# Weight buffers and stationary operands of a two-layer transformer kernel moved to multiples of 1024 bytes in a partition

**Profiler page.** One profiled execution on the slowest core, in us unless ns is written; L12 is line 12 of the kernel. 1 busy time (PEld: TensorE's weight loads), 2 busy tenths in 40 slices (PEclk: granted clock), 3 DMA queues, 4 the chain that ended last, 5 costly groups with the idle time before them and its releaser, 6 DMA issues.

```text
span 1517.4 us, 19396 instructions
## 1 busy us (share of the span) xinstructions
PE 1492.7 (98%) x6950; PEld 1231.5 (81%) x6950; DVE 1167.6 (77%) x963; ACT 946.3 (62%) x835; POOL 37.4 (2%) x69
## 2 busy tenths in 40 slices
PE   7999999999999999999999999999999999999997
PEld 5888888888888888888888888888888888888885
DVE  4565455555565688898898898888889888889886
ACT  5435434434434477777767777776777776777774
POOL 2002000000010000000000000000000000000000
PEclk9969999999996999999999999999999999999999
DMA  9726555555530389999989999999999998999993
GB/s 342 223 82 186 183 192 193 180 182 164 185 108 29 111 318 379 363 338 388 375 304 373 373 339 367 384 329 346 378 363 340 385 374 300 374 379 342 371 381 115
DMA packets 217452, 433.78 MB, mean 286 GB/s; under 512 B 7000, under 2 KB 9296, under 8 KB 217280
## 3 DMA queue, kind: packets, MB, share of 16 engines
q1 hardware_dynamic: 215360, 426.40, 78.7%
q0 software_dynamic: 2048, 6.78, 2.0%
HBM read 432.11 MB, written 1.05 MB: 285 GB/s over the span
## 4 chain that ended last, share of the span: by engine, by line
PE 94%; DMA 3%; DVE 2%; ACT 1%; issue 0%; SPq 0%; DVEq 0%
PE bank L374 28%; PE bank L376 28%; PE bank L375 27%; DMA raw<-in_w_in 3%; PE bank L1471 2%; PE bank L1356 1%; PE bank L1424 1%; DVE wlo L341 1%; PE bank L1299 1%; PE bank L1367 1%; PE bank L1392 0%; PE bank L1574 0%; PE bank L1575 0%; PE bank L1562 0%; PE bank L1563 0%
## 5 line engine op out<-in xcount | busy, mean ns | idle before, releaser
L341 DVE TENSOR_TENSOR wlo<-raw,whi 128x2048 fp32r<-128x2048 f32 (+1 forms) x404 | 922.0, 2286 | 219.5 <-ACT whi L336 219.0
L336 ACT ACTIVATE whi<-raw 128x2048 fp32r<-128x2048 f32 (+1 forms) x404 | 773.4, 1916 | 418.3 <-PE bank L376 406.0
L374 PE MATMUL bank<-whi,xTh 128*128 128x512 f32 (+1 forms) x1360 | 534.9, 393 | 6.2 <-issue 3.6
L376 PE MATMUL bank<-whi,xTl 128*128 128x512 f32 (+1 forms) x1360 | 527.6, 388 | 0.0
L375 PE MATMUL bank<-wlo,xTh 128*128 128x512 f32 (+1 forms) x1360 | 526.4, 387 | 0.0
L374 PEld LDWEIGHTS bank<-whi,xTh 128*128 128x128 f32 x1360 | 256.1, 188 | 60.9 <-DVE wlo L341 6.0
L376 PEld LDWEIGHTS bank<-whi,xTl 128*128 128x128 f32 x1360 | 255.8, 188 | 53.3
L375 PEld LDWEIGHTS bank<-wlo,xTh 128*128 128x128 f32 x1360 | 256.3, 188 | 49.5
L374 PE MATMUL bank<-whi,gTh 128*128 128x512 f32 x544 | 215.6, 396 | 0.0
L375 PE MATMUL bank<-wlo,gTh 128*128 128x512 f32 x544 | 214.9, 395 | 0.0
L376 PE MATMUL bank<-whi,gTl 128*128 128x512 f32 x544 | 214.5, 394 | 0.0
(11 more groups left out here) (212 smaller groups left out, 670.1 us busy)
## 6 DMA issues: line engine op xcount, KB each, us to landing
raw<-in_expert_w SPq DMA_DIRECT2D x336, 1024.0 KB, 6.1
raw<-in_ffn_w SPq DMA_DIRECT2D x42, 1024.0 KB, 5.0
raw<-in_w_in SPq DMA_DIRECT2D x16, 1024.0 KB, 5.5
raw<-in_w_out SPq DMA_DIRECT2D x8, 1024.0 KB, 8.0
big<-in_cmp_w POOLq DMA_DIRECT2D x4, 1024.0 KB, 10.2
ct<-in_consts SPq DMA_DIRECT2D x1, 1370.0 KB, 15.8
raw<-in_w_in SPq DMA_DIRECT2D x2, 560.0 KB, 18.4
x<-in_x SPq DMA_DIRECT2D x1, 1024.0 KB, 4.9
```

The costliest lines, as they stand in the source:

```text
L336: nc.scalar.activation(u.hi[:, 0:n], u.raw[:, 0:n], ACT.Copy).then_inc(s_hi, 1)
L341: nc.vector.tensor_tensor(u.lo[:, 0:n], u.raw[:, 0:n], u.hi[:, 0:n].bitcast(F32), ALU.subtract).then_inc(s_lo, 1)
L374: nc.tensor.matmul(o, xh, wh, start=start, stop=False)
L376: return nc.tensor.matmul(o, xl, wh, start=False, stop=stop)
```

**Timings so far.**

- median of 3 runs: 1511.08 us (1507.88 to 1514.66)
- profiled execution, its own time: 1519.16 us
- span in the profile: 1517.4 us
- TensorE matmul busy: 1492.7 us (98%)
- TensorE weight load busy: 1231.5 us (81%)
- VectorE busy: 1167.6 us (77%)
- ScalarE busy: 946.3 us (62%)
- mean granted TensorE clock: 0.979
- HBM traffic: 433.78 MB, mean 286 GB/s

**Reference program.**

```python
def swiglu(x, w1, w3, w2):
    return (jax.nn.silu(x @ w1) * (x @ w3)) @ w2

def moe_swiglu(x, router, w1, w3, w2):
    logits = (x @ router).astype(jnp.float32)
    top_v, top_i = lax.top_k(logits, TOP_K)
    top_w = jax.nn.softmax(top_v, axis=-1)
    gate = jnp.sum(jax.nn.one_hot(top_i, N_EXPERTS, dtype=jnp.float32) * top_w[..., None], axis=-2).astype(x.dtype)
    out = jnp.zeros_like(x)
    for e in range(N_EXPERTS):
        out = out + gate[..., e:e + 1] * swiglu(x, w1[e], w3[e], w2[e])
    return out
...
def reference(x, attn_norm_g, w_in, q_norm_g, k_norm_g, cmp_pe, cmp_w1, cmp_w2, sgu_norm_g, sgu_w,
              sgu_b, pool_w, pool_scale, conv_w, mix_out_norm_g, w_out, ffn_norm_g, ffn_w1, ffn_w3,
              ffn_w2, router_w, expert_w1, expert_w3, expert_w2):
    for layer in range(DEPTH):
        hn = rms_norm(x, attn_norm_g[layer])
        x = x + hybrid_mixer(hn, w_in[layer], q_norm_g[layer], k_norm_g[layer], cmp_pe[layer],
                             cmp_w1[layer], cmp_w2[layer], sgu_norm_g[layer], sgu_w[layer],
                             sgu_b[layer], pool_w[layer], pool_scale[layer], conv_w[layer],
                             mix_out_norm_g[layer], w_out[layer])
        hn = rms_norm(x, ffn_norm_g[layer])
        i = layer // 2
        if layer % 2 == 0:
            x = x + swiglu(hn, ffn_w1[i], ffn_w3[i], ffn_w2[i])
        else:
            x = x + moe_swiglu(hn, router_w[i], expert_w1[i], expert_w3[i], expert_w2[i])
    return x
```

**Patch.** Tensors take an alignment as an argument. `raw`, `gTh`, `gTl`, `xTh` and `xTl` get 1024 bytes; `whi` and `wlo` are declared right behind `raw` and have 8192 bytes each, so they come to lie on multiples of 1024 as well. `gkc` and `w2c` (768 bytes together) go ahead of `raw`; `gTh`, `gTl`, `big` and `zero` are declared earlier than before, and `ct` later, on 64 bytes. No instruction is added or taken away.

```diff
-        def sb(name, shape, dt=F32):
-            return ctx.enter_context(nc.sbuf_tensor(name, shape, dt))
+        def sb(name, shape, dt=F32, align=32):
+            return ctx.enter_context(nc.sbuf_tensor(name, shape, dt, align_bytes=align))
...
-        raw = [sb(f"raw{i}", [P, UW]) for i in range(RAW)]
+        small = [sb("gkc", [P, HD]), sb("w2c", [P, 2, HD])]
+        raw = [sb(f"raw{i}", [P, UW], F32, 1024) for i in range(RAW)]
         whi = [sb(f"whi{i}", [P, UW], F32R) for i in range(SPL)]
         wlo = [sb(f"wlo{i}", [P, UW], F32R) for i in range(SPL)]
-        ct = sb("ct", [P, cwidth])
+        gTh = sb("gTh", [P, NT, 4, P], F32R, 1024)
+        gTl = sb("gTl", [P, NT, 4, P], F32R, 1024)
+        xTh = sb("xTh", [P, KC, S], F32R, 1024)
+        xTl = sb("xTl", [P, KC, S], F32R, 1024)
+        big = sb("big", [P, 4096])
+        big_at = nc.sbuf_base - 4 * 4096
         x = sb("x", [P, NT, D])
         xn = sb("xn", [P, NT, D])
         xn_at = nc.sbuf_base - 4 * NT * D
-        xTh = sb("xTh", [P, KC, S], F32R)
-        xTl = sb("xTl", [P, KC, S], F32R)
+        zero = sb("zero", [P, P], F32R)
         pr = sb("pr", [P, NT, D_IN])
         pr_at = nc.sbuf_base - 4 * NT * D_IN
...
+        ct = sb("ct", [P, cwidth], F32, 64)
...
-        gkc = sb("gkc", [P, HD])
+        gkc = small[0]
...
-        big = sb("big", [P, 4096])
-        big_at = nc.sbuf_base - 4 * 4096
         w1c = big[:, :].rearrange("p (k a n) -> p k a n", k=2, a=16)
-        w2c = sb("w2c", [P, 2, HD])
+        w2c = small[1]
...
-        gTh = sb("gTh", [P, NT, 4, P], F32R)
-        gTl = sb("gTl", [P, NT, 4, P], F32R)
...
-        zero = sb("zero", [P, P], F32R)
```

**Outcome.** Faster: a run takes 0.83% less time than it did.

The changed kernel takes 1495.39 us (median of 6, 1492.44 to 1508.21), the kernel before beside it 1511.33 us (median of 6). The ratio is 0.9917, with a 95% interval of 0.9887 to 0.9946: 12.5 us less. The profiled execution took 1508.21 us, with a span of 1506.4 us against 1517.4 us.

A forecast was written before the change was run, and what follows sets the result against it. TensorE was taken to bound the kernel; 1632 gT matmuls times 6.1 ns gave 10 us, so 1511 - 10 = 1501 us, range 1450 to 1514 us, with a 0.62 chance of faster by over 0.5%.

The forecast's parts named there:

- What bounds the kernel: Whole kernel: TensorE bounds it, holding 94% of the chain that ended last, nearly all in three passes of fp32r matmuls.
- The hint in the trace: Matmul starts: 0.227 us apart with xTh or xTl stationary, 0.233 us with gTh or gTl; 1632 x 6.1 ns is 10 us.
- The reason given for it: gT matmuls: gTh and gTl, 608 past a multiple of 1024, alone start off a multiple of 64 bytes; fixing it gains 10 us.
- nothing would change if alignment did not set gT apart: gT matmuls: without an alignment effect, time stays within noise of 1511 us; chance of within 0.5% 0.30.
- The part held possible below 1501 us: xT and gT matmuls: time above 213.3 ns for 512 columns might partly go, at most 55 + 32 = 87 us, or 1424 us.
- The opposite side: xT matmuls: operands on one residue meet, xT falls to gT's pitch, 4080 x 6.1 ns = 25 us, 1536 us; slower 0.08.
- The DMA: DMA queue: mostly waits for a buffer that VectorE must free, 1204.9 us in all, so transfers aren't the limit.

**Why the prediction was right in time and wrong in its reason.**

The main cause of the measured gain: in the kernel before, the stationary tensors gTh and gTl started at a distance from the moving weights that was no multiple of 256 bytes (608 and 128 past a multiple of 1024, so 480), and each of their 1632 matmuls took 233.3 ns from start to start. The change makes the distance a multiple of 256, and they take 227.0 ns (means over the trace): 1632 x 6.3 ns = 10.3 us of TensorE's path, of some 11 us measured at like clocks. It is shown from both sides. In the kernel before, 288 bytes of padding ahead of gTh, which make the distance 768, gave a ratio of 0.9932 (0.9901 to 0.9963), and the step fell to 226.9 ns. In the changed kernel, a shift of gTh and gTl by 32 bytes took the gain back: ratio to before 1.002 (0.9994 to 1.0046), step 233.2 ns.

- **What bounds the kernel: right.** TensorE holds 94% of the chain before and after. What a gT matmul gains in time is gained by the whole kernel: TensorE's busy time fell by 10.2 us, and no wait grew in its place.
- **The hint in the trace: right, and it carried the sum.** Same shape, same moving tiles, same clock, yet 233 against 227 ns. The prediction took the difference times the count, 1632 x 6.1 ns = 10 us, and forecast 1501 us. The measured ratio of 0.9917 is 12.5 us, and at like clocks the difference is some 11 us.
- **The reason given for it: wrong.** The prediction said that gT was slow because it was the only operand that did not start on a multiple of 64 bytes. With gT moved to a multiple of 64 (704 past) the kernel before gained nothing: ratio 1.0002, step 233.4 ns. With gT on a multiple of 256 (768 past) it gained nothing either: 0.9991 and 232.6 ns. With the weights, xT and gT all 64 past, the changed kernel kept its gain, 1492.85 us, with steps of 226.9 and 227.4 ns. With only the weights shifted by 32 bytes, gT and xT were slow (233.3 and 233.2 ns) although both lay on multiples of 1024: 1527.85 us. What counts is the distance between the two operands. The forecast came out by luck: the change sets both quantities right at once, and gT was off in both. The prediction also said that nothing would change if alignment did not set gT apart; alignment did not, and the time fell all the same. An engineer who had acted on the stated reason, and aligned gT to 64, would have gained nothing.
- **The part held possible below 1501 us, up to 87 us from xT and the weights: it did not come.** xT's distance to the weights was 768, a multiple of 256, before the change. Its step was 227.3 ns and is 227.6 ns. The 13 to 14 ns above the 213.3 ns that the prediction counted for 512 columns at 2.4 GHz stayed in every fast group of every run. The Trainium skill, "TensorE: Matmul & The Clock Gate", section "Back-to-back issue gap", gives about 216 ns for an isolated gap of 512 columns, and about 131 ns for a matmul in a sustained stream of weight loads and matmuls. Here, in such a stream of fp32r matmuls, no group went below a mean of 226.9 ns, and the measurement decides for this kernel. Where the 13 to 14 ns come from was not tried.
- **The opposite side, 1536 us because operands on one residue meet: it did not come.** With one residue for all operands, xT's matmuls take 227.6 ns, as before. The size was right for the reverse, though: with xT alone 32 bytes off its place in the changed kernel, the time was some 23 us above the changed kernel (ratio 1.0067 to before), where 25 us had been counted. Of the 4080 matmuls in that sum, 3984 have 512 columns, and each lost some 5.7 ns.
- **The DMA: right to leave it out.** The xT step is the same in the dense stage, where the DMA engines are half idle, and in the expert stage, where they are not. The windows of the changed kernel (columns: us, busy us and instructions of PE, PEld, DVE, ACT and POOL, granted clock, DMA share, GB/s) show both:

```profile
250.00:450.00 200.00, 200.00 (x1010) 167.63 (x1009) 115.97 (x138) 84.89 (x86) 5.14 (x9) 1.00 0.53 171
...
800.00:1000.00 200.00, 199.80 (x917) 165.32 (x916) 179.09 (x107) 148.99 (x105) 0.00 (x0) 1.00 1.02 372
```

  TensorE's timeline of the changed kernel gives 0.227 us for an xT matmul in either window (the second row of the dense stage is 24 starts after the first, and the expert stage gives 849.78 - 846.38 = 3.40 us for 15 starts, 0.2267 us):

```profile
299.99 0.39 PE L377 MATMUL bank<-whi,xTl 128*128 128x512 f32 x1
...
305.43 0.39 PE L377 MATMUL bank<-whi,xTl 128*128 128x512 f32 x1
```

  5.44/24 = 0.2267 us. The Trainium skill, "SBUF — State Buffer", section "SBUF: two separate sides", says that DMA and engine ports cannot contend; the trace agrees, with 0.2267 us at a DMA share of 0.53 and of 1.02.

What stays open is the mechanism. The loads of the next stationary operand run while the present moving operand streams (a weight load takes 188 ns inside a step of 227 ns), so the two reads may get in each other's way by their addresses; no run shows that. The steps from an xT matmul to the gT matmul behind it don't settle it: they took 235.0 ns in the kernel before and 225.9 ns with gT moved to 704 past (means of 51), although the steps within gT were 233.3 and 233.4 ns. Nor was it tried whether the moving operand that counts is that of the same matmul or of the one before, since all weight buffers have one residue.

**What to carry to other kernels.**

When two groups of matmuls of the same shape have different steps, compute the start address of both operands and their distance before blaming one tensor's alignment. In a stream of fp32r matmuls with a new 128x128 stationary operand each, make the distance between the stationary and the moving start a multiple of 256 bytes; here it was worth 6 ns of 233 and cost a pad of 288 bytes. Giving all operands a common large alignment is a safe way to get there, but the alignment itself is not what pays.

**What the runs showed of the hardware.**

- The step of a 512-column fp32r matmul with its own weight load is 227 ns when the distance is a multiple of 256 bytes, and 233 ns for each other remainder seen (32, 64, 128, 224), whichever operand is moved. Remainders of 96, 160 and 192, and those that are no multiple of 32, were not tried.
- Distances of 256 and 768 past a multiple of 1024 (slices of xT in the kernel before) were as fast as those of 0 and 512 (after): 227.3 and 227.6 ns.
- The same program took from 1492.44 to 1508.21 us as its mean granted clock went from 0.989 to 0.977, more than the change is worth. Steps read at the full clock separate the kernels where single times do not.
